# One head's routing in one block behind dot 21, its list turned ahead of combine 22

## The diff under test

All 13 routing steps of the first head run behind dot 21, instead of steps 0 to 3 behind dot 21, 4 to 7 behind dot 22, 8 to 11 behind dot 23 and 12 behind dot 24. The turn of its list (la1) moves from behind combine 24 to behind combine 21, after the projection pieces wB0 and wB1, and wB1 moves from behind combine 22 to behind combine 21. The root on ScalarE and the row scale on VectorE move along, into the block.

```diff
--- before.py
+++ after.py
@@ -201,7 +201,7 @@
 
 QUARTER = (2, 3, 0, 1)
 
-HALF_ROUTE = (((0, 1, 2, 3), (4, 5, 6, 7), (8, 9, 10, 11), (12,)),
+HALF_ROUTE = ((tuple(range(13)),),
               ((0, 1), (2, 3), (4, 5), (6, 7), (8, 9), (10,), (11,), (12,)))
 ROUTE_FROM = (21, 30, 38)
 FIRST_ROUTE = {ROUTE_FROM[w] + i: (w, steps) for w in range(2) for i, steps in enumerate(HALF_ROUTE[w])}
@@ -249,10 +249,12 @@
     WORK += [(_z, "v", MERGE_AT[_i], MERGE_AT[_i] + 2, (5, 6, 7, 2)[_i % 4])]
 WORK += [("wA0", "v", 12, 13, 5), ("wA1", "v", 13, 14, 6), ("wA2", "v", 15, 16, 7), ("wA3", "v", 17, 18, 5),
          ("tA0", "a", 14, 15, 2), ("tA1", "a", 15, 16, 2), ("tA2", "a", 17, 18, 6), ("tA3", "a", 18, 19, 2),
-         ("pq1", "a", 19, 20, 3), ("ps1", "a", 20, 20, 7), ("la1", "v", 24, 24, 2), ("lb1", "v", 37, 37, 5)]
-SECOND_PIECES = ((21, 21), (22, 22), (23, 23), (24, 24))
+         ("pq1", "a", 19, 20, 3), ("ps1", "a", 20, 20, 7), ("lb1", "v", 37, 37, 5)]
+SECOND_PIECES = ((21, 21), (21, 21), (23, 23), (24, 24))
 for _i, (_b, _drain) in enumerate(zip((6, 5, 3, 7), (28, 29, 29, 31))):
     WORK += [(f"wB{_i}", "b", SECOND_PIECES[_i][1], _drain, _b)]
+    if _i == 1:
+        WORK += [("la1", "v", 21, 21, 2)]
 WORK += [("hB0", "a", SECOND_AT + 3, SECOND_AT + 3, 5), ("hB1", "a", SECOND_AT + 4, SECOND_AT + 4, 4), ("pq2", "a", 33, 34, 5), ("ps2", "a", 35, 36, 5),
          ("fq0", "a", 36, 37, 4)]
 for _n in range(2, N_UNITS):
@@ -1518,6 +1520,8 @@
                 weigh(q)
                 for job in work_until("a", q):
                     keep_work(job)
+                if q == ROUTE_FROM[0]:
+                    root(A, 4)
                 if q in FIRST_ROUTE and 10 in FIRST_ROUTE[q][1]:
                     half_exp(FIRST_ROUTE[q][0])
                 for n in range(2, N_UNITS):
@@ -1525,8 +1529,6 @@
                         list_exp(n)
                 if q in QUARTER_AT:
                     quarter_squares(QUARTER_AT.index(q))
-                if q == ROUTE_FROM[0] + 1:
-                    root(A, 4)
                 if q in HIGH_AT:
                     high_rows(HIGH_AT.index(q))
                 if q == SECOND_AT:
@@ -2077,6 +2079,8 @@
                 if q == ROUTE_FROM[0]:
                     work_need(dve, "ps1")
                 for step in steps:
+                    if (w, step) == (0, 10):
+                        row_scale(A)
                     half_step(w, step)
                 for n in range(2, N_UNITS):
                     steps = steps_at(n, q)
@@ -2124,8 +2128,6 @@
                 dot(q)
                 if q == ROUTE_FROM[0]:
                     sum_quarters()
-                if q == ROUTE_FROM[0] + 2:
-                    row_scale(A)
                 if q == NORM_AT[A]:
                     dve.wait_ge(gffn_landed, 16)
                     norm_rows(A)
```

## The program it belongs to

```python
def merge_branches(gate_a, gate_b, ya, yb, w_branch_a, w_branch_b, w_out):
    m = jax.nn.sigmoid(gate_a) * (ya @ w_branch_a) + jax.nn.sigmoid(gate_b) * (yb @ w_branch_b)
    return m @ w_out

def one_block(hb):                     # in peer(); 8 heads, 128 keys, top 16
    q = (hb @ w_q).reshape(PEER_BLOCK, PEER_HEADS, 2, PEER_HALF)
    s = jnp.einsum('thcd,hcnd->thcn', q, sub_keys).astype(jnp.float32)
    sv, si = lax.top_k(s, PEER_TOPK)
    cand = (sv[:, :, 0, :, None] + sv[:, :, 1, None, :]).reshape(PEER_BLOCK, PEER_HEADS, kk)
    cidx = (si[:, :, 0, :, None] * PEER_KEYS + si[:, :, 1, None, :]).reshape(PEER_BLOCK, PEER_HEADS, kk)
    fv, fpos = lax.top_k(cand, PEER_TOPK)
    eidx = jnp.take_along_axis(cidx, fpos, axis=-1)
    wts = jax.nn.softmax(fv, axis=-1)
    act = jax.nn.gelu(jnp.einsum('thkd,td->thk', u[eidx], hb).astype(jnp.float32), approximate=False)
    return jnp.einsum('thk,thkd->td', (wts * act).astype(hb.dtype), v[eidx])
```

## Baseline

| | before |
|---|---|
| time, median of 3 | 960.36 us |
| profiled execution: its time, its span | 959.98 us, 957.8 us |
| PE busy | 737.1 us (77%) |
| DVE busy | 590.5 us (62%) |
| ACT busy | 383.5 us (40%) |
| POOL busy | 299.9 us (31%) |
| mean granted TensorE clock | 0.740 |
| DMA moved | 347.39 MB, mean 363 GB/s |

### Profiler output for the unedited kernel

One profiled execution on the slowest core, in us unless ns is written; L12 is line 12 of the kernel. 1 busy time (PEld: TensorE's weight loads), 2 busy tenths in 40 slices (PEclk: granted clock), 3 DMA queues, 4 the chain that ended last, 5 costly groups with the idle time before them and its releaser, 6 DMA issues.

```text
span 957.8 us, 13022 instructions
## 1 busy us (share of the span) xinstructions
PE 737.1 (77%) x4618; PEld 380.4 (40%) x4618; DVE 590.5 (62%) x1472; ACT 383.5 (40%) x1175; POOL 299.9 (31%) x317
## 2 busy tenths in 40 slices
PE   6999999999998878666766666765756766766664
PEld 4777877586665424113323212311411411211121
DVE  2121554474658897767788667677767766745454
ACT  2141442333246544336574334345334334333344
POOL 3100020203324443432344433433333433333330
PEclk9999999999999787855767655755855855555555
DMA  9932239609999999999999999999999999999994
GB/s 328 296 133 89 88 122 314 232 21 366 421 425 423 427 425 426 426 426 427 426 426 427 426 427 426 427 426 424 426 427 426 426 426 427 427 426 428 426 425 168
DMA packets 67670, 347.39 MB, mean 363 GB/s; under 512 B 8931, under 2 KB 14150, under 8 KB 30726
## 3 DMA queue, kind: packets, MB, share of 16 engines
q0 software_dynamic: 42352, 306.16, 76.3%
q1 hardware_dynamic: 25120, 40.34, 12.4%
q10 hardware_dynamic: 134, 0.08, 0.0%
HBM read 344.03 MB, written 3.54 MB: 363 GB/s over the span
## 4 chain that ended last, share of the span: by engine, by line
DMA 41%; PE 39%; DVE 8%; ACT 6%; issue 5%; POOL 0%; DVEq 0%; POOLq 0%; ACTq 0%
DMA uv<-in_peer_uv,idx 40%; PE ps L708 13%; PE ps L1138 6%; DVE uv L2048 4%; PE ps L818 3%; PE ps L1151 3%; PE ps L1062 2%; PE ps L1116 2%; PE ps L799 1%; PE ps L700 1%; ACT wz L1463 1%; ACT acts L1460 1%; ACT L1452 1%; ACT acts L1452 1%; DMA cst<-shape_constants 1%
## 5 line engine op out<-in xcount | busy, mean ns | idle before, releaser
L2048 DVE CUSTOM_DVE_ANT_0 uv<-ps,uv 128x1024 f32<-128x1024 f32 x288 | 350.8, 1222 | 193.2 <-DMA uv<-in_peer_uv,idx 160.4
L669 POOL DMA_INDIRECT uv<-in_peer_uv,idx x288 | 275.6, 957 | 459.2 <-PE ps L1138 393.7
L1138 PE MATMUL ps<-uv,wz 128*32 128x256 f32 x2304 | 268.0, 554 | 192.3 <-ACT wz L1463 191.9
L1452 ACT ACTIVATE acts<-dots 128x1 f32<-128x1 f32 x288 | 58.1, 202 | 363.6 <-DVE dots L2048 363.3
L1138 PEld LDWEIGHTS ps<-uv,wz 128*32 128x32 f32 x2304 | 54.6, 130 | 372.4 <-ACT wz L1463 346.9
L708 PE MATMUL ps<-hT,ring 128*128 128x256 f32 (+2 forms) x512 | 124.9, 403 | 0.0
L708 PEld LDWEIGHTS ps<-hT,ring 128*128 128x128 f32 x512 | 97.3, 192 | 23.6 <-issue 1.4
L1463 ACT ACTIVATE wz<-cst,acts 128x32 f32<-128x32 f32 x288 | 92.6, 321 | 9.4
L1460 ACT ACTIVATE acts<-acts,wT 128x1 f32<-128x1 f32 x288 | 84.8, 295 | 9.3
L1116 PE MATMUL ps<-hla,e 128*128 128x512 f32 x160 | 78.6, 583 | 10.5 <-DVE dots L2048 9.4
L1116 PE MATMUL ps<-hlb,e 128*128 128x512 f32 x128 | 74.2, 679 | 0.0
(11 more groups left out here) (338 smaller groups left out, 713.2 us busy)
## 6 DMA issues: line engine op xcount, KB each, us to landing
ring<-in_w_in SPq DMA_DIRECT2D x8, 2048.0 KB, 9.1
uv<-in_peer_uv,idx POOLq DMA_INDIRECT x288, 20.2
tslot<-in_w_out SPq DMA_DIRECT2D x2, 2048.0 KB, 19.9
ring<-in_w_peer_q SPq DMA_DIRECT2D x2, 2048.0 KB, 19.0
tslot<-in_w_branch_a SPq DMA_DIRECT2D x2, 1024.0 KB, 10.1
tslot<-in_w_branch_b SPq DMA_DIRECT2D x1, 2048.0 KB, 16.7
ring<-in_w_out SPq DMA_DIRECT2D x1, 2048.0 KB, 8.8
tslot<-in_w_peer_q SPq DMA_DIRECT2D x1, 2048.0 KB, 8.3
```

The lines of the kernel that those rows point to most:

```text
L669: pool.indirect_dma_start(uv[s][:, :], None, peer_uv, bass.IndirectOffsetOnAxis(ap=idx[:, u, at:at + 1], axis=0)).then_inc(uv_landed[s], 16)
L1138: ins = pe.matmul(ps[32 * c:32 * c + 32, bank, c0:c0 + 256], wz[q % NS], uv[s][:, D + 256 * c:D + 256 * c + 256], start=opens, stop=True, ...
L1452: act.activation(acts[:, 0, s:s + 1], dots[:, s:s + 1], ACT.Gelu).then_inc(gelu_done, 1)
L2048: dve.tensor_tensor_reduce(u, rows, u, 1.0, 0.0, ALU.mult, ALU.add, dots[:, s:s + 1]).then_inc(dotted, 1)
```

## Timing with the edit

The edit hardly moved the run time (+0.42%).

The changed kernel took 964.19 us (median; 963.88 to 965.36) against 960.46 us for the kernel before, measured beside it: a ratio of 1.0042, 95% interval 1.0033 to 1.0052, or 3.73 us slower. The time lies inside the stated range, but the loss is about twice the forecast one.

The account below looks back on a forecast made before the run. Transfers, near 425 GB/s from 225 us on, were taken to bound the kernel. A hole of about 2.2 us before gather 28's data, never given back, was to lift 960.4 us to a predicted 962.3 us, range 960.2 to 964.4.

Parts of the forecast that it names:

- the end moves with the transfers: From 225 us on, near 425 GB/s: only a change that empties the DMA queue or fills a hole moves the end.
- an earlier list gains nothing: The first head's list: no hole to fill, so turning it earlier gains nothing, although its gather waits 2.51 us for it.
- when gather 28 would come: Gather 28, needing the buffer combine 22 frees, is issued near 300.4 us instead of 292.39.
- The restart: After gather 28's issue near 300.4 us, its data flows near 303.5; shortest landing 5.6 us, about 2.5 its own megabyte.
- TensorE below the transfers in every stretch: From 225 to 930 us TensorE, VectorE and ScalarE all stay below the DMA share of 1.00 to 1.02.
- when the queue runs dry: Gather 27 lands at 299.4 us, the weight load's remaining 0.8 MB adds 1.9: dry near 301.3, hole about 2.2 us.
- The other way: Near 301 us the load's remainder or a hidden gather start-up bridges the gap: 960.4 us; within 0.2% had chance 0.44.
- A step that missed without showing: Gathers 31 to 35 come some 4 to 5 us late against a backlog of 8 us and cost nothing.

## Review

### Why the prediction was right in kind and wrong in size

**The main cause.** The change made the kernel 3.73 us slower (964.19 against 960.46 us) because 3.7 us worth of transfer is missing between 298 and 308 us, and the kernel is bound by its transfers, at about 425 GB/s, from 225 us on. The block of routing on VectorE, 9.5 us long, and the turn and copy of the list behind it hold dot 22 back by 9.0 us, from 287.7 to 296.7 us once the 1.34 us are taken off by which the profiled execution was late from the start. Combine 22, the TensorE step behind dot 22, frees the buffer that gather 28 takes; it comes as late, and GpSimd waits 10.81 us before it can issue that gather, at 301.70 us. By then the transfers under way are used up. With that one gather given a free buffer the hole from 298 to 308 us vanished (431 and 418 GB/s instead of 221 and 301). The block also makes combine 25 late, which gather 33 needs, so that the time stayed at 963.91 us until the two projection pieces ahead of combine 25 were moved as well. With these pieces moved alone it was 964.14 us; with both cures, and block and list untouched, the kernel took 961.33 us beside 960.83 for the kernel before (ratio 1.0005, 0.9996 to 1.0015).

**What held.** That the end moves with the transfers, that an earlier list gains nothing (961.33 us with it and both cures, no faster than the kernel before), and when gather 28 would come: 300.4 us was forecast and 300.36 measured, on the clock of the kernel before, which is the changed kernel's less 1.34 us. The restart held nearly. Forecast was 3.1 us from the issue of the gather to the flow of data; in the trace the rate passes 400 GB/s at 305.0 us, 3.3 us after the issue. Counted in missing bytes, as the dry moment is below, it is 2.7 us: 1.73 MB moved from 302.5 to 308.5 us, 1.9 us of transfer less than at full rate, so the queue was in effect empty until 304.4 us. The prediction also had TensorE below the transfers in every stretch; from 290 to 300 us it was busy for 10.00 of 10 us in the kernel before. That did not matter here, as the DMA share was 1.02 in that stretch, and one projection piece more ahead of combine 22 cost nothing (960.62 beside 960.52 us).

**The step that failed: when the queue runs dry.** The prediction took the landing of gather 27 (299.4 us) and added 0.8 MB of a 2 MB weight load, 1.9 us, to reach 301.3 us and a hole of 2.2 us. Measured, 0.31 MB moved from 300 to 302.5 us where 1.06 MB would have at 424 GB/s, so 1.77 us are missing; the queue was in effect dry at 302.5 less 1.77, or 300.7 us, which is 299.4 us on the clock of the kernel before, and the hole was 3.7 us (to 304.4 less 1.34, or 303.1 us). So the 1.9 us added for the load is the term that fails: the load added nothing behind 299.4 us. In the kernel before, it was indeed only 1.30 of 2.10 MB done at that time, but beside it the queues had moved 30.13 MB of gathers since 200 us. Gathers 0 to 27 are 28 x 1.049 or 29.36 MB, so 0.77 MB of the 30.13 were already of gathers 28 and later, which are issued from 292.39 us on. The changed kernel has none of these in time: its gather queue stood at 29.36 MB when it ran dry, and in the 17.2 us behind its issue the load moved 1.99 MB instead of 1.30. The load took the place of the missing gathers, in time that the prediction had already counted. The other way, that the queue holds out because the load has more left, is out with the same numbers.

So bytes make the backlog (what is issued and not yet moved), and not landing times. The Trainium skill, "DMA: Bandwidth & Descriptors", section "Queues, rings and completion order", says that each DMA engine takes turns between the queues that have work, a packet at a time; by that rule a load moves faster when the queue beside it empties, and the trace agrees: 18.5 us to landing instead of 27.7. The landing time by itself is a poor measure, though: it was 24.6 us with the block one dot later and 18.6 us with the projection piece moved alone, while both had gather 28 issued 13.7 us behind the load and no hole before 308 us.

**A step that missed without showing.** The prediction said that gathers 31 to 35 would be 4 to 5 us late against a backlog of 8 us and cost nothing. They are 5.4 to 5.7 us late on the clock of the kernel before, a little more than forecast, and the conclusion was wrong. The backlog is the term that was too large: at 305.97 us, where the kernel before issues gather 33, 32.23 of the 34.60 MB of gathers 0 to 32 and 1.94 of the load's 2.10 MB had moved, so 2.5 MB or 6.0 us were left. With a free buffer for gather 28, gather 33 comes 5.4 us later and takes some 2.7 us to start, 8.1 us in all: an estimated hole of 2 us. In the changed kernel this costs next to nothing (416, 418 and 423 GB/s from 308 to 323 us), because the first hole has already put all transfers off by 3.7 us; that this step did the forecast of the time no harm was luck. With the first hole closed by a free buffer for gather 28, the second one, at 308 to 323 us, took 3.0 us of transfer and left the time at 963.91 us; with the block one dot later, gather 28 in time and gather 33 late, the kernel took 962.46 us.

**The other parts of the change.** The projection piece moved ahead of combine 22 costs nothing by itself (960.62 beside 960.52 us, ratio 0.9997, 0.9987 to 1.0006), although gather 28 then comes 3.4 us later. The block alone, with the piece and the turn of the list where they were before, took 966.69 us, with gather 28 and gather 29 both late. So the early piece and the early turn together are worth up to 2.5 us beside the block, though in that kernel's trace the piece that gather 29 waits for ran at a granted clock of 0.50 and took 6.04 us instead of 3.72.

**What stays open.** Whether the 0.5 us between 961.33 and 960.83 us is anything: its interval holds no change, but three of the ten runs took 962.65 us or more, and the only trace of that kernel is of the slowest, in which 3.1 us of transfer are still missing. The two cures were not put on the kernel before, so no run excludes that they gain something of their own, which the block then takes away; but the kernel before had no hole to close there (420 to 429 GB/s from 298 to 323 us). What the early piece and the early turn of the list are worth one by one beside the block was not measured.

### What to carry to other kernels

In a kernel that is bound by its transfers, price a block of work put between two uses of a buffer by bytes: what is issued and not yet moved when the last release happens, against the time until the next issue plus the start-up of a transfer. Take from a trace of the old kernel only the bytes of transfers that the new one will also have issued by then, and treat a load on another queue as bytes that fill gaps, not as time behind them. Done so here, as an estimate, the gathers 0 to 27 had 5.2 MB left when the load was issued and the load 2.1 MB, 17.2 us at 424 GB/s from 282.2 us: dry at 299.4 us, where the changed kernel was in effect dry on the same clock. And follow the delay down the whole chain of releases: when one late release is cured, the next one that hangs on the same late work (here gather 33 behind gather 28) takes over almost the whole loss.

### What the runs showed of the hardware

- The queues did not move at full rate up to their last byte. From 300 us on only 0.29 MB of the weight load was left in the changed kernel, and it took about 2 us; the rate fell in half-microsecond stretches from 299 over 188 and 90 to 12 GB/s. With the two later projection pieces moved alone, 0.63 MB of the load moved in the 2.5 us from 298 us on, where 1.06 MB would at full rate. The last line of the view is the stretch in which the rate is full again:

```profile
300.00:300.50 0.50, 0.28 (x8) 0.16 (x8) 0.40 (x2) 0.24 (x2) 0.00 (x0) 1.00 0.77 299
300.50:301.00 0.50, 0.50 (x9) 0.21 (x2) 0.00 (x0) 0.43 (x3) 0.00 (x0) 1.00 0.49 188
301.00:301.50 0.50, 0.50 (x6) 0.13 (x8) 0.00 (x0) 0.32 (x1) 0.00 (x0) 1.00 0.24 90
301.50:302.00 0.50, 0.50 (x9) 0.11 (x8) 0.44 (x1) 0.00 (x0) 0.30 (x1) 0.59 0.03 12
...
305.00:305.50 0.50, 0.50 (x4) 0.41 (x4) 0.50 (x3) 0.35 (x2) 0.20 (x2) 1.00 1.07 442
```

- TensorE's granted clock fell at different times in the same code. The two projection pieces behind combine 21 took 8.30 us in the changed kernel where the clock was 0.83 from 290 to 294 us, and 9.75 us in the profiled execution of the kernel with both cures (the free buffer and the later pieces), where the clock was 0.51 from 290 to 294 us. They took 7.17 us where the clock stayed at 1.00, in the kernel with the free buffer alone. All three clocks were at 1.00 up to 285 us, and in all three TensorE stood idle for 1.46 us ahead of combine 21. The same pieces, in the same place, so took 7.17 to 9.75 us, and a release that waits for them moves with their end.
